# Exponentials behind the second and fourth copy, a reordered beginning, and two output reads moved to VectorE

**Profiler page.** How to read it: one execution, slowest core, us unless ns; L and a number is a source line. 1 busy time by engine, 2 the same in 40 slices (tenths; PEclk the granted TensorE clock), 3 DMA queues, 4 the chain that set the end, 5 groups by cost and what they waited for, 6 DMA issues and landing times.

```text
span 1458.0 us, 24099 instructions
## 1 busy us (share of the span) xinstructions
PE 1432.5 (98%) x8896; PEld 1298.8 (89%) x8896; DVE 836.2 (57%) x1792; ACT 636.4 (44%) x1388; POOL 583.0 (40%) x885
## 2 busy tenths in 40 slices
PE   8999999999999999999999999999999999999998
PEld 8998888888889999999999999999998899987887
DVE  4333103343345353232298898889889678897662
ACT  5434003131131120010198898888889655633220
POOL 2110003545541011010268767867866886403221
PEclk9999999999999999999999999999999999999999
DMA  5533113543322011035076568546624687635442
GB/s 171 153 123 101 49 60 121 163 136 115 112 73 82 22 50 48 11 87 113 15 138 137 95 101 142 115 70 142 134 47 142 201 318 248 247 113 188 143 153 94
DMA packets 179621, 173.96 MB, mean 119 GB/s; under 512 B 72431, under 2 KB 137872, under 8 KB 176432
## 3 DMA queue, kind: packets, MB, share of 16 engines
q1 hardware_dynamic: 176992, 163.44, 41.1%
q10 hardware_dynamic: 2448, 8.91, 1.5%
q0 software_dynamic: 64, 0.07, 0.1%
HBM read 123.27 MB, written 49.12 MB: 118 GB/s over the span
## 4 chain that ended last, share of the span: by engine, by line
PE 49%; POOL 27%; issue 13%; DVE 6%; DMA 2%; ACT 1%; POOLq 0%; DVEq 0%; SPq 0%; ACTq 0%
PE banks L1065 19%; PE banks L1059 14%; PE banks L2811 7%; POOL pa_f_diag L1454 6%; POOL in_h_rstd L586 4%; POOL pa_parts L1485 3%; POOL pa_rinv L1475 3%; POOL in_out L591 3%; POOL pa_ob L1489 2%; PE banks L2243 2%; POOL pa_gr L1478 2%; DVE in_out L872 2%; PE banks L2279 1%; PE banks L2222 1%; PE banks L1054 1%
## 5 line engine op out<-in xcount | busy, mean ns | idle before, releaser
L1059 PE MATMUL banks<-in_w_hi,in_xt_hi 128*128 128x512 f32 (+1 forms) x680 | 242.7, 357 | 2.0 <-ACT in_out L637 1.1
L1059 PE MATMUL banks<-in_w_hi,in_xt_lo 128*128 128x512 f32 (+1 forms) x680 | 237.8, 350 | 0.0
L1059 PE MATMUL banks<-in_w_lo,in_xt_hi 128*128 128x512 f32 (+1 forms) x680 | 237.2, 349 | 0.0
L1625 DVE TENSOR_TENSOR pa_pt_lo<-banks,pa_pt_hi 128x512 fp32r<-128x512 f32 (+2 forms) x320 | 192.9, 607 | 26.4 <-ACT pa_pt_hi L1569 24.9
L1065 PE MATMUL banks<-in_xt_hi,in_w_hi 128*128 128x384 f32 (+1 forms) x576 | 192.5, 334 | 0.9 <-DVE in_w_lo L770 0.7
L1065 PE MATMUL banks<-in_xt_hi,in_w_lo 128*128 128x384 f32 (+1 forms) x576 | 189.4, 329 | 0.0
L1065 PE MATMUL banks<-in_xt_lo,in_w_hi 128*128 128x384 f32 (+1 forms) x576 | 189.0, 328 | 0.0
L1539 ACT ACTIVATE pa_s_ring<-pa_s_ring,pa_low 128x1024 f32<-128x1024 f32 (+2 forms) x192 | 173.5, 904 | 18.8 <-DVE pa_low L1604 18.1
L1569 ACT ACTIVATE pa_pt_hi<-banks 128x512 fp32r<-128x512 f32 (+2 forms) x320 | 164.0, 533 | 33.9 <-PE banks L1658 32.4
L1658 PE MATMUL banks<-ident,pa_s_ring 128*128 128x128 f32 x1088 | 172.5, 274 | 6.0 <-DVE pa_pt_lo L1625 5.3
L1674 PE MATMUL banks<-pa_pt_hi,pa_vs 128*128 128x256 f32 x576 | 164.2, 300 | 0.0
(11 more groups left out here) (309 smaller groups left out, 2933.3 us busy)
## 6 DMA issues: line engine op xcount, KB each, us to landing
sa_k_c<-in_cache_k_dram SPq DMA_DIRECT2D x8, 2048.0 KB, 8.7
sa_v_c<-in_cache_v_dram SPq DMA_DIRECT2D x28, 512.0 KB, 4.9
out_dram<-in_out SPq DMA_DIRECT2D x34, 256.0 KB, 2.1
out_dram<-op_x ACTq DMA_DIRECT2D x17, 512.0 KB, 3.3
scratch_qk_t<-in_t_hi SPq DMA_DIRECT2D x32, 256.0 KB, 2.6
scratch_qk_t<-in_t_lo SPq DMA_DIRECT2D x32, 256.0 KB, 3.0
pa_q_l<-scratch_qk_t SPq DMA_DIRECT2D x16, 512.0 KB, 13.2
pa_ks<-scratch_qk_t SPq DMA_DIRECT2D x16, 512.0 KB, 6.5
```

What stands on the lines that cost most here:

```text
L1059: mm = pe.matmul(ps[:, u % NBANK, 0:n], tile_of(xa, t)[:, k, :], wa[:, k, c0:c0 + n], start=(k == 0 and q == 0), stop=(k == KT - 1 and q = ...
L1625: dve.tensor_tensor(pt_lo[g % 2][:, b:b + nb, cols], ps_t[:, turn_use(h, j, n) % 3, 0:nb * P].rearrange("p (b q) -> p b q", q=P), pt_hi[g ...
```

**Timings so far.**

| what | before |
|---|---|
| median of 3 runs | 1459.71 us (1459.27 to 1460.79) |
| profiled execution: own time / span of its trace | 1459.71 / 1458.0 us |
| TensorE matmul busy | 1432.5 us (98%) |
| VectorE, ScalarE, GpSimd busy | 836.2 us (57%), 636.4 us (44%), 583.0 us (40%) |
| granted TensorE clock | full in all slices |
| 640 to 1180 us: copy of a turned 128x512 chunk, ScalarE | 597 ns x224 |
| 640 to 1180 us: low part of a 128x512 chunk, VectorE | 687 ns x224 |
| 640 to 1180 us: exponential of 128x1024, ScalarE | 1155 ns x80 |
| 640 to 1180 us: read of a turned output 128x256, ScalarE | 376 ns x64 |

**Reference program.**

```python
h = rmsnorm(x, norm_g)
proj = jnp.einsum('btd,de->bte', h, w_in)
pu, pg, q, k, v, ag, fl, cb, cc, cx, cgate = jnp.split(proj, _split_points(), axis=-1)
...
s = jnp.einsum('bqhd,bkhd->bhqk', qblk, K, preferred_element_type=jnp.float32) * scale
s = s + fblk[..., None] - fkT          # cumulative log forget gates
s = jnp.where(mask[None, None], s, -jnp.inf)
p = jax.nn.softmax(s, axis=-1)
return jnp.einsum('bhqk,bkhd->bqhd', p.astype(V.dtype), V)
...
b = o.reshape(B, T, D_ATT).astype(h.dtype) * jax.nn.silu(ag)
```

**Change tried.** In ScalarE's loop over the turned chunks of a tile with more than one chunk, the exponentials come after the second and the fourth copy and no longer after the first and the third. The read of the turned output of pairs 4 and 5 of every head (counted from 0) goes from ScalarE, where it stands after a tile's second copy, to VectorE, where it stands after a tile's last subtraction, in tiles 13 and 15. In the input, the second weight row is split ahead of the second token tile, the third token tile is squared and normalised between the weight rows, and TensorE begins with the first two weight rows for the first token tile, without the eight warming transposes that stood there.

```diff
@@ input stage, ScalarE (VectorE alike, with norm_x(2) after k == 5)
         split_w(0)
+        split_w(1)
         split_xt(1)
-        for k in range(1, KT):
+        for k in range(2, KT):
             split_w(k)
-        square_x(2)
+            if k == 4:
+                square_x(2)
         split_xt(2)
@@ input stage, TensorE
         turn(1)
-        warm(8)
-        pe.wait_ge(xt_l, 4)
-        for k in range(KT):
+
+        def first_rows(t, k):
             pe.wait_ge(w_lo_done, k + 1)
+            pe.wait_ge(xt_l, 2 * t + k // (KT // 2) + 1)
+            for half in range(2):
+                mm = by_rows(unit(GATE, t, half), t, k, half * HALF, HALF)
+                if k == KT - 1:
+                    mm.then_inc(proj, 1)
+
+        for t in range(2):
+            for k in range(2):
+                first_rows(t, k)
+        for k in range(2, KT):
             for t in range(2):
-                for half in range(2):
-                    mm = by_rows(unit(GATE, t, half), t, k, half * HALF, HALF)
-                    if k == KT - 1:
-                        mm.then_inc(proj, 1)
-            if k == KT - 2:
+                first_rows(t, k)
+            if k == KT - 3:
                 turn(2)
@@ prompt attention
+    READ_BY_DVE = (4, 5)
@@ prompt attention, ScalarE
         def read_output(h, g):
             act.wait_ge(o_turned, h * NG + g + 1)
             after(act, ob_done, 2 * (h * NG + g - 1))
+            if g == READ_BY_DVE[-1] + 1:
+                act.wait_ge(gated, h * NG + g)
...
-                for n in range(max(len(banks), 2 * n_exp - 1)):
+                late = 1 if len(banks) > 1 else 0
+                for n in range(max(len(banks), 2 * n_exp - 1 + late)):
...
-                    if n % 2 == 0 and n // 2 < n_exp:
+                    if n % 2 == late and n // 2 < n_exp:
                         exp_chunk(*nxt, n // 2)
...
-                        if ended:
+                        if ended and ended[1] not in READ_BY_DVE:
                             read_output(*ended)
@@ prompt attention, VectorE
+        def read_output(h, g):
+            dve.wait_ge(o_turned, h * NG + g + 1)
+            after(dve, ob_done, 2 * (h * NG + g - 1))
+            if g == READ_BY_DVE[0]:
+                dve.wait_ge(gated, h * NG + g)
+            dve.tensor_copy(parts[:, g % 2, :, :, :].rearrange("p t s d -> p (t s d)"),
+                            ps_o[g % 2][:, 0:2 * P]).then_inc(gated, 1)
...
                                           ALU.subtract).then_inc(lo_done, 1)
+                    if n == slots - 1 and j % 2 == 1:
+                        ended = pair_ended(h, j - 1, LAG)
+                        if ended and ended[1] in READ_BY_DVE:
+                            read_output(*ended)
```

More of the change, by code:

```diff
@@ L782, in on_dve @@
         split_w(0)
+        split_w(1)
         split_xt(1)
-        for k in range(1, KT):
+        for k in range(2, KT):
             split_w(k)
-        norm_x(2)
+            if k == 5:
+                norm_x(2)
         split_xt(2)
@@ L1077, in on_pe @@
         turn(1)
-        warm(8)
-        pe.wait_ge(xt_l, 4)
-        for k in range(KT):
+        def first_rows(t, k):
             pe.wait_ge(w_lo_done, k + 1)
-            for t in range(2):
-                for half in range(2):
-                    mm = by_rows(unit(GATE, t, half), t, k, half * HALF, HALF)
-                    if k == KT - 1:
-                        mm.then_inc(proj, 1)
-            if k == KT - 2:
+            pe.wait_ge(xt_l, 2 * t + k // (KT // 2) + 1)
[6 more added lines that the diff above has]
+                first_rows(t, k)
+        for k in range(2, KT):
+            for t in range(2):
+                first_rows(t, k)
+            if k == KT - 3:
                 turn(2)
@@ L1577, in on_act @@
                             copy_output(*ended)
-                    if n == min(1, max(len(banks), 2 * n_exp - 1) - 1) and j % 2 == 1:
+                    if n == min(1, max(len(banks), 2 * n_exp - 1 + late) - 1) and j % 2 == 1:
                         ended = pair_ended(h, j - 1, LAG)
-                        if ended:
+                        if ended and ended[1] not in READ_BY_DVE:
                             read_output(*ended)
```

**Predicted.** The prediction took TensorE, almost without a gap in the prompt attention, as the bound. It summed 1459.7 + 5 + 6 - 1.5 to about 1469 us and predicted 1468.5 us, range 1455 to 1473.

**Outcome.** New time over old: 1.0061, so slower.

The changed kernel took 1469.38 us (median of 4 runs, 1468.0 to 1469.87) against 1460.25 us before (4 runs): a ratio of 1.0061, 95% interval 1.0049 to 1.0073. It is 9.1 us slower.

A forecast was written before the change was run, and what follows sets the result against it.

The forecast's parts named there:

- That the attention offers 5.3 us at most: Prompt attention: TensorE's one repeated wait, for a turned chunk's low half, is 5.3 us in 8 waits; no more can be gained.
- The fifth pair's read: VectorE's read after tile 13's last subtraction ends at 872.0, the product ran at 871.37: 0.65 us later, 8 heads, 5 us.
- The sixth pair's read: VectorE's read after tile 15's last subtraction ends at 879.95, the product ran at 879.06: 0.9 us later, seven heads, 6 us.
- The reordered beginning: Input's beginning: two products of the first tile start at 11.6 us, the first before at 13.19; a gain of 1.5 us.
- The rival: Prompt attention and beginning: VectorE's reads fit, 5.3 and 1.5 us are gained, 1453 us; chance 0.2 for faster by over 0.2%.

**Why the prediction was right.**

I forecast 1468.5 us and slower; 1469.38 us was measured against 1460.25. The main cause is the place of the moved reads in VectorE's order of work. They stand behind a tile's last subtraction, while TensorE wants the bank back early in the next tile, and so it waits 14.4 us in 15 waits. With the same VectorE read behind the second subtraction the kernel took 1453.16 us, with the reads back on ScalarE 1455.68, and with nothing but the late reads added to the old kernel 1479.63.

- **That the attention offers 5.3 us at most.** The one repeated wait of before, 0.66 us per head for the low part of a turned chunk, is gone in the changed kernel, as forecast. It is not a free gain, though: where the reads don't stand in the way the same wait comes back for the next chunk, at 2.4 us with VectorE reading behind the second subtraction, and at 4.5 us with ScalarE reading.
- **The fifth pair's read, 0.65 us later per head.** The sum was worked out as 872.0 against 871.37: copy, exponential, two copies, two subtractions and the read in a chain. The trace has that chain link by link, and TensorE waits 1.17 us at its end (1.41 in the last head). Net of the 0.66 us that it no longer waits, that is 0.5 us per head, or 4 us; 5 were forecast. From the second copy's start to the read's end the chain took 3.60 us (869.86 to 873.46), 0.3 less than the 3.9 put for it, as its steps overlap a little: the exponential began 0.10 us before the copy ahead of it ended, and the last two subtractions took 0.94 us to the read's start where 1.11 had been put. TensorE for its part wanted the bank 0.15 us sooner after that copy.
- **The sixth pair's read, 0.9 us later in seven heads.** Measured 0.70 us, or 4.9 us; 6 were forecast. Here no long exponential is involved, only the chunk's own way over ScalarE's copy, VectorE's subtraction and the read: with the late reads alone added to the old kernel this wait is 0.70 us too.
- **The reordered beginning, a gain of 1.5 us.** The attention begins 1.2 us earlier (first masked score row on VectorE at 725.8, 727.0 before), but the mechanism was half wrong. I put TensorE's first product at 11.6 us; in this profile it started at 12.62 (13.19 before). The eight turnings just before it took 1.91 us instead of 1.04, as they ran at about half the pace, and the first products were slow too. In the profiles of two kernels with the same beginning it did start at 11.65 us (reads back on ScalarE) and 11.44 (VectorE's read behind the second subtraction), and the attention began 2.4 and 3.2 us earlier than before. More of the gain came from what I had not counted: before, TensorE waited 1.10 us for ScalarE's first gate, which then started at 26.40; now it starts at 24.75 and the wait is gone. The profile of the start, TensorE's rows (start, duration, operation, count):

```profile
11.05 1.91 PE L1058 MATMUL banks<-ident,in_x 128*128 128x128 f32 x8
12.62 0.57 PE L1063 MATMUL banks<-in_w_hi,in_xt_hi 128*128 128x260 f32 x1
12.98 0.42 PE L1063 MATMUL banks<-in_w_lo,in_xt_hi 128*128 128x260 f32 x1
```

- **What the sum left out.** The span grew by 9.8 us. The attention, from TensorE's first product of a low part with the values to its last, grew by 10.3 (411.8 to 422.1). Waits of 14.4 for 5.3 us make 9.1 of that; the other 1.2 comes in steps of under 0.2 us, which the list of waits doesn't hold, and their cause is open. The beginning gave back 1.2. Behind the attention about 0.7 us were lost on balance: TensorE waited 2.40 us for GpSimd (0.9 before) and then ran for some 3.5 us at a granted clock of 0.54, but it waited 1.0 us for VectorE's low parts of the sample keys, where it had waited 2.3, and 0.5 us less for the low part of the output weights.

That the total came within 1 us of the forecast is in part luck: the two reads had been put at 11 us together and are 9.1 net of the old wait, the beginning's gain was put 0.3 too high, and the small steps and the loss behind the attention, which the sum didn't have, filled the gap.

The Trainium skill's page "PSUM — Partial Sum Buffer", in its section "Engine vs sequencer instructions", says that the queues of ScalarE and VectorE are strict first in, first out, and that matmuls start in program order. The traces agree: the read waited behind subtractions on which it does not depend, and TensorE's later products waited behind one, for 1.17 us. The Trainium skill's page "VectorE: DVE Perf Modes", in its section on the errata, gives VectorE, for an instruction from PSUM to SBUF, 120 cycles plus the number of elements over the speed-up of its mode, at 0.96 GHz. Without a speed-up that makes 0.39 us for 256 elements, an estimate, where the trace has 0.41.

The rival, that VectorE is early enough for the reads to fit and the kernel takes 1453 us, comes true once the read is moved up by two subtractions: 1453.16 us. Its terms don't: of the 5.3 us of waits 2.4 come back, and the beginning gave 3.2 us in that profile, not 1.5. The stated range, from 1455 us, left this rival out.

**What to carry to other kernels.**

When work moves from a busy engine to another, cost its new place in that engine's order, not only its duration: find the instruction that hands the buffer back, list what now stands ahead of it, and compare its end with the moment at which the bottleneck wants the buffer. Here a read of 0.41 us cost TensorE 14.4 us of waits, or none, depending on two subtractions ahead of it. And where one engine is busy 98% of the span, add up its waits by cause: the totals of that view accounted for the change within 2 us, while the busy shares showed nothing of it.

**What was not expected of the hardware.**

TensorE's granted clock fell to its lower level after waits much shorter than I would have thought worth counting. In the changed kernel it waited 2.40 us, from about 1160.5 to 1163, while busy at the full clock before; the busy times by window, with the granted clock third from the end, show 0.54 for the next 3.5 us, that is mostly the lower of its two levels (1.2 GHz against 2.4):

```profile
1158.00:1160.00 2.00, 2.00 (x15) 1.78 (x14) 1.42 (x3) 1.24 (x3) 1.92 (x2) 1.00 0.82 221
1160.00:1163.50 3.50, 1.10 (x9) 0.87 (x8) 1.11 (x2) 0.73 (x2) 3.34 (x8) 1.00 1.03 363
1163.50:1167.00 3.50, 3.50 (x19) 3.50 (x18) 1.51 (x3) 1.15 (x3) 3.19 (x5) 0.54 0.98 333
```

With the late reads alone added to the old kernel it fell also after waits of 0.65 and 0.99 us with some products between them, to 0.54 over the next 3.5 us (17 instructions started where the next 3.5 us had 31, some 1.6 us lost). But the same two waits in the six heads before left it at full, and so did single waits of 1.17 us, and one of 1.41, in the changed kernel's attention. The length of the waits alone doesn't decide it, and what does stays open. The Trainium skill's page "TensorE: Matmul & The Clock Gate", in its table under "What's actually happening", has the array at 1.2 GHz when idle and at 2.4 when kept busy; the levels agree with these rows.

The clock at the start also bears on a comparison of the three kernels with the new beginning, whose input stages are the same. In one profile each their first masked score row came at 725.8 (the change), 724.6 (reads back on ScalarE) and 723.8 us (VectorE's read behind the second subtraction), so of the 16.2 us between the two places of VectorE's read about 2 lie ahead of the attention, where these kernels don't differ. TensorE's rows of the start in the second and in the third:

```profile
10.06 1.94 PE L1058 MATMUL banks<-ident,in_x 128*128 128x128 f32 x8
11.65 0.57 PE L1063 MATMUL banks<-in_w_hi,in_xt_hi 128*128 128x260 f32 x1
```

```profile
10.18 1.16 PE L1058 MATMUL banks<-ident,in_x 128*128 128x128 f32 x8 [0.60 <-DVE in_xt_lo L758]
11.44 0.39 PE L1063 MATMUL banks<-in_w_hi,in_xt_hi 128*128 128x260 f32 x1
```

The eight turnings took 1.91 us in the change, 1.94 in the second kernel and 1.16 in the third. In the second the window from 10 to 12 us has the lower clock:

```profile
10.00:12.00 2.00, 1.98 (x10) 1.98 (x10) 2.00 (x4) 1.10 (x2) 0.00 (x0) 0.50 1.06 409
```

For the change that column says 1.00 there, so that its clock was low is inferred from the equal pace. The fifth product starts at 13.58 us in the change and at 12.02 in the third kernel: 1.6 of the 2 us are there by then. Why the clock rose at another time in each profile stays open.
